# A second set of decay buffers for the linear attention, and the next group's decays computed inside the current one

**Profile.** The page is one execution under the profiler, slowest core; times in us unless marked ns, Lnnn a source line. Parts: engine busy times, 40 slices in busy tenths (PEclk is TensorE's granted clock), DMA queues, the critical chain, the costliest instruction groups (busy, mean ns, idle before and its releaser), DMA issues.

```text
span 2142.1 us, 49696 instructions
## 1 busy us (share of the span) xinstructions
PE 1771.3 (83%) x21464; PEld 1113.7 (52%) x21464; DVE 532.6 (25%) x1021; ACT 296.8 (14%) x594; POOL 172.7 (8%) x300
## 2 busy tenths in 40 slices
PE   3799877878699997899876499677769998878993
PEld 1679554445466664466443388444446664434551
DVE  0444456644200000000000644556320000000002
ACT  1232211211000000000001342212100000000001
POOL 4300000000000000000002230000000000000000
PEclk9799656788799999999998699657879999999997
DMA  8632233482056999999994494124817999999995
GB/s 284 179 120 74 74 99 99 144 325 102 16 201 258 370 410 411 408 393 399 408 415 172 132 230 135 60 85 145 334 56 295 389 401 409 416 407 409 406 410 210
DMA packets 122948, 551.00 MB, mean 257 GB/s; under 512 B 18498, under 2 KB 46436, under 8 KB 73732
## 3 DMA queue, kind: packets, MB, share of 16 engines
q1 hardware_dynamic: 91092, 487.85, 58.2%
q0 software_dynamic: 17424, 49.67, 8.2%
q10 hardware_dynamic: 14368, 12.59, 1.9%
HBM read 520.98 MB, written 29.07 MB: 257 GB/s over the span
## 4 chain that ended last, share of the span: by engine, by line
PE 62%; DMA 22%; DVE 8%; ACT 3%; issue 3%; SPq 1%; ACTq 0%; POOL 0%; DVEq 0%; POOLq 0%
PE ps L1899 20%; DMA arena<-in_w_down 17%; PE ps L1914 11%; PE ps L1661 8%; PE ps L1655 4%; PE ps L1820 4%; PE ps L1612 2%; PE ps L1699 2%; DMA dring<-in_w_mod 2%; PE ps L1755 2%; PE ps L1879 2%; PE ps L1720 2%; DMA arena<-in_w_up 1%; DVE arena L1301 1%; DVE arena L1334 1%
## 5 line engine op out<-in xcount | busy, mean ns | idle before, releaser
L1899 PE MATMUL ps<-arena 128*32 128x256 f32 x11264 | 649.0, 386 | 62.3 <-DMA arena<-in_w_gate 37.4
L1899 PEld LDWEIGHTS ps<-arena 128*32 128x32 f32 x11264 | 358.6, 111 | 337.2 <-DMA arena<-in_w_gate 55.3
L1914 PE MATMUL ps<-arena 128*32 128x256 f32 x5632 | 331.2, 384 | 29.9 <-DMA arena<-in_w_down 24.0
L1914 PEld LDWEIGHTS ps<-arena 128*32 128x32 f32 x5632 | 178.8, 111 | 159.2 <-issue 41.3
L1575 DVE TENSOR_TENSOR arena<-arena,ps 128x256 f32<-128x256 f32 x88 | 33.1, 418 | 803.8 <-ACT arena L994 803.8
L994 ACT ACTIVATE arena<-ps 128x256 f32<-128x256 f32 x88 | 29.0, 381 | 562.2 <-PE ps L1899 562.2
L1661 PE MATMUL ps<-hT_hi,sub_hi 128*128 128x512 f32 (+2 forms) x240 | 94.3, 393 | 7.2 <-DVE sub_lo L1190 6.4
L1612 PE MATMUL ps<-dring,scol 128*32 128x256 f32 x768 | 75.3, 533 | 23.5 <-DMA dring<-in_w_mod 23.5
L1190 DVE TENSOR_TENSOR sub_lo<-dring,sub_hi 128x768 fp32r<-128x768 f32 (+2 forms) x54 | 55.8, 1037 | 154.5 <-ACT sub_hi L864 154.5
L1569 DVE COPY arena<-ps 128x512 f32<-128x512 f32 x46 | 31.8, 691 | 248.9 <-PE ps L1879 248.9
L1661 PE MATMUL ps<-hT_lo,sub_hi 128*128 128x512 f32 (+2 forms) x240 | 93.6, 390 | 0.0
(11 more groups left out here) (245 smaller groups left out, 1743.6 us busy)
## 6 DMA issues: line engine op xcount, KB each, us to landing
arena<-in_w_gate SPq DMA_DIRECT2D x128, 1024.0 KB, 14.2
arena<-in_w_up SPq DMA_DIRECT2D x128, 1024.0 KB, 16.5
arena<-in_w_down SPq DMA_DIRECT2D x128, 1024.0 KB, 20.4
dring<-in_w_mod SPq DMA_DIRECT2D x48, 1024.0 KB, 5.5
dring<-in_w_in SPq DMA_DIRECT2D x12, 1536.0 KB, 11.4
yd<-arena ACTq DMA_DIRECT2D x176, 64.0 KB, 7.7
rows<-modd POOLq DMA_DIRECT2D x20, 512.0 KB, 5.8
dring<-in_w_out SPq DMA_DIRECT2D x4, 1536.0 KB, 8.3
```

Source lines behind the costliest of these rows:

```text
L1899: mm = pe.matmul(psum[j][32 * g:32 * g + 32, at:at + QW], xT3[:, kk, 32 * j:32 * j + 32], w[:, c * D + g * QW:c * D + (g + 1) * QW], start ...
L1914: mm = pe.matmul(psum[3 + j][32 * g:32 * g + 32, 0:QW], gT4[:, j, c, 32 * m:32 * m + 32], w[:, c * D + g * QW:c * D + (g + 1) * QW], start ...
```

**Timings so far.**

| quantity | value |
|---|---|
| median of 3 runs | 2145.73 us (2145.04 to 2151.86) |
| profiled execution | 2143.98 us, span 2142.1 us |
| TensorE (PE) busy | 1771.3 us, 83% |
| VectorE (DVE) busy | 532.6 us, 25% |
| ScalarE (ACT) busy | 296.8 us, 14% |
| chain that ended last | PE 62%, DMA 22%, DVE 8%, ACT 3% |
| L1771 (group outputs) | 96 matmuls, median 421 ns, first at 259.8 us, last at 1480.0 us |

**Task.**

```python
def gla_scan(q, k, v, log_g, s0):
    ...
    def step(state, inp):
        qc, kc, vc, gc = [t.astype(jnp.float32) for t in inp]
        cum = jnp.cumsum(gc, axis=2)
        o_inter = jnp.einsum('bhtd,bhde->bhte', qc * jnp.exp(cum), state)
        decay = jnp.exp(jnp.where(order_mask, cum[:, :, :, None, :] - cum[:, :, None, :, :], -jnp.inf))
        att = jnp.einsum('bhtd,bhsd,bhtsd->bhts', qc, kc, decay)
        o = o_inter + jnp.einsum('bhts,bhse->bhte', att, vc)
        end = cum[:, :, -1:, :]
        new_state = (jnp.exp(end[:, :, 0, :])[..., None] * state
                     + jnp.einsum('bhsd,bhse->bhde', kc * jnp.exp(end - cum), vc))
        return new_state, o
    ...

def gla_bidir(q, k, v, g_f, g_b, s_f, s_b):
    o_f, s_f_new = gla_scan(q, k, v, g_f, s_f)
    flip = lambda t: jnp.flip(t, axis=2)
    o_b, s_b_new = gla_scan(flip(q), flip(k), flip(v), flip(g_b), s_b)
    return o_f + flip(o_b), s_f_new, s_b_new
```

**Change tried.** There are two sets of the six buffers; the second takes the free end of `tmp` and of `hT`. The differences of group n+1 are computed by VectorE at the start of group n, its exponentials by ScalarE behind the key copy of group n, and its products with q and k by VectorE behind the masked scores of group n. The wait is now on `group_done` of two groups back. The end-of-tile factors in `stat` have two places. The steps of the neighbourhood attention are laid out anew: two (layer 0) or one (layer 1) ahead of the first group, then (1, 2, 1) or (1, 1, 0) per group, so that the tail has 6 steps in place of 8, or 3 in place of 4. The wait of TensorE for the scaled keys stands behind the taking of a bank.

```diff
@@ -254,7 +254,8 @@
         ca4 = cacc.rearrange("p (c s n) -> p c s n", c=2, s=2)
         hT3 = hT.rearrange("p (k t) -> p k t", k=KD)
         gout3 = gout.rearrange("p (t n) -> p t n", t=NT)
-        X64, X32, Qd, Kd, QI, KI = (tmp[:, i * T:(i + 1) * T] for i in range(6))
+        gla_sets = [[tmp[:, i * T:(i + 1) * T] for i in range(6)],
+                    [tmp[:, 6 * T:7 * T], tmp[:, 7 * T:8 * T]] + [hT[:, NT * NWID + i * T:NT * NWID + (i + 1) * T] for i in range(4)]]
         tb = sb("tb", [42, P])
 
         psum = [ctx.enter_context(nc.psum_tensor(f"ps{i}", [P, 512], F32)) for i in range(8)]
@@ -348,8 +349,14 @@
             return items[n * len(items) // of:(n + 1) * len(items) // of]
 
 
+        def na_ahead(l):
+            return 2 if l < DEPTH - 1 else 1
+
         def na_between(l):
-            return (1, 1, 2) if l < DEPTH - 1 else (1, 0, 1)
+            return (1, 2, 1) if l < DEPTH - 1 else (1, 1, 0)
+
+        def na_before_tail(l):
+            return na_ahead(l) + len(GROUPS) * sum(na_between(l))
 
 
         TAIL = 5
@@ -357,7 +364,7 @@
         def tail_steps(l):
 
             n = len(tiles_out(l)) * NH
-            at = len(GROUPS) * sum(na_between(l))
+            at = na_before_tail(l)
             return [(at + j, share(range(TAIL), j, n - at)) for j in range(n - at)]
 
         GROUPS = [(d, f) for d in range(2) for f in range(2)]
@@ -365,7 +372,7 @@
         def na_steps(l, n_g, stage):
 
             before, between, behind = na_between(l)
-            at = n_g * (before + between + behind) + (0, before, before + between)[stage]
+            at = na_ahead(l) + n_g * (before + between + behind) + (0, before, before + between)[stage]
             return range(at, at + na_between(l)[stage])
 
         def zbuf(n_g):
@@ -921,8 +928,12 @@
                         if n + 1 < len(lst):
                             na_exp(n + 1)
 
-                na_exp(0)
-                for n_g, (d, f) in enumerate(GROUPS):
+                def decays(n_g):
+
+                    if n_g >= len(GROUPS):
+                        return
+                    d, f = GROUPS[n_g]
+                    X64, X32, Qd, Kd, QI, KI = gla_sets[n_g % 2]
                     act.wait_ge(*past("diffs", l, d, f))
                     qs, ks = (1, 0) if d == 0 else (0, 1)
                     did(act.activation(KI, KI, ACT.Exp, scale=-1.0 / TAU), "kexp", l, d, f)
@@ -935,12 +946,17 @@
                     did(act.activation(Qd, Qd, ACT.Exp, scale=1.0 / TAU))
                     did(act.activation(QI, cum4[:, d, f, :], ACT.Exp, scale=1.0 / TAU))
                     endc = cum4[:, d, f, :].rearrange("p (t n) -> p t n", t=NT)[:, :, P - 1 if d == 0 else 0]
-                    did(act.activation(stat[:, 0:NT], endc, ACT.Exp, scale=1.0 / TAU), "factors", l, d, f)
-                    na(na_steps(l, n_g, 0))
+                    did(act.activation(stat[:, n_g % 2 * NT:(n_g % 2 + 1) * NT], endc, ACT.Exp, scale=1.0 / TAU), "factors", l, d, f)
+
+                na_exp(0)
+                decays(0)
+                na(range(na_ahead(l)))
+                for n_g, (d, f) in enumerate(GROUPS):
                     did(act.copy(kit.rearrange("p (t n) -> p t n", t=NT),
                                  full("kt", l, d, f)[:, :].rearrange("p (t n) -> p t n", t=NT)), "w_act", "kt", l, d, f)
-                    na(na_steps(l, n_g, 1))
-                    na(na_steps(l, n_g, 2))
+                    decays(n_g + 1)
+                    for stage in range(3):
+                        na(na_steps(l, n_g, stage))
 
                 def tail(part):
                     nt = len(tiles_out(l))
@@ -1304,7 +1320,7 @@
                 def na(steps):
                     for n in steps:
 
-                        before_tail = len(GROUPS) * sum(na_between(l))
+                        before_tail = na_before_tail(l)
                         mine = share(taps, n, before_tail) if n < before_tail else []
                         na_finish(n)
                         if n + 2 < len(lst):
@@ -1317,25 +1333,30 @@
                             tap(j, ct)
                         na_out(n)
 
-                na_max(0)
-                na_max(1)
-                own()
-                did(dve.memset(states[:, :], 0.0))
-                for n_g, (d, f) in enumerate(GROUPS):
-                    if n_g:
-
-                        dve.wait_ge(*past("group_done", l, *GROUPS[n_g - 1]))
-                    own()
+                def differences(n_g):
+
+                    if n_g >= len(GROUPS):
+                        return
+                    d, f = GROUPS[n_g]
+                    X64, X32, Qd, Kd, QI, KI = gla_sets[n_g % 2]
+                    if n_g >= 2:
+                        dve.wait_ge(*past("group_done", l, *GROUPS[n_g - 2]))
                     c = cum4[:, d, f, :]
-                    refs = ((X64, 128, 63 if d == 0 else 64), (X32, 64, 31 if d == 0 else 32),
-                            (Qd, 32, 15 if d == 0 else 16), (KI, 128, 127 if d == 0 else 0))
+                    refs = ((KI, 128, 127 if d == 0 else 0), (X64, 128, 63 if d == 0 else 64), (X32, 64, 31 if d == 0 else 32),
+                            (Qd, 32, 15 if d == 0 else 16))
                     for X, w, r in refs:
                         cv = c.rearrange("p (n w) -> p n w", w=w)
                         did(dve.tensor_tensor(X.rearrange("p (n w) -> p n w", w=w), cv,
                                               cv[:, :, r:r + 1].to_broadcast([P, T // w, w]), ALU.subtract))
                     own()
                     did(dve.tensor_scalar(Qd, Qd, CLAMP, -CLAMP, ALU.min, ALU.max), "diffs", l, d, f)
-                    na(na_steps(l, n_g, 0))
+
+                def scaled(n_g):
+
+                    if n_g >= len(GROUPS):
+                        return
+                    d, f = GROUPS[n_g]
+                    X64, X32, Qd, Kd, QI, KI = gla_sets[n_g % 2]
                     dve.wait_ge(*past("kexp", l, d, f))
                     did(dve.tensor_tensor(KI, KI, k3[:, f, :], ALU.mult), "kint", l, d, f)
                     dve.wait_ge(*past("factors", l, d, f))
@@ -1348,24 +1369,37 @@
                     did(dve.tensor_tensor(Qd, Qd, q3[:, f, :], ALU.mult))
                     did(dve.tensor_tensor(Kd, Kd, k3[:, f, :], ALU.mult))
                     did(dve.tensor_tensor(QI, QI, q3[:, f, :], ALU.mult), "scaled", l, d, f)
-                    na(na_steps(l, n_g, 1))
+
+                na_max(0)
+                na_max(1)
+                own()
+                did(dve.memset(states[:, :], 0.0))
+                own()
+                differences(0)
+                na(range(na_ahead(l)))
+                scaled(0)
+                for n_g, (d, f) in enumerate(GROUPS):
+                    differences(n_g + 1)
+                    na(na_steps(l, n_g, 0))
 
                     order = gla_order(d)
                     kv = full("kv", l, d, f)
                     for j in range(NT - 1):
                         own()
-                        t = order[j]
+                        t = n_g % 2 * NT + order[j]
                         for hh in range(2):
                             key = ("w_dve", "kv", l, d, f) if (j, hh) == (NT - 2, 1) else ()
                             r = slice(hh * DKP, (hh + 1) * DKP)
                             a0, a1 = (2 * j + hh) * DV, (2 * j + 2 + hh) * DV
                             did(dve.scalar_tensor_tensor(states[r, a1:a1 + DV], states[r, a0:a0 + DV],
-                                                         stat[r, t:t + 1], kv[r, t * DV:(t + 1) * DV], ALU.mult, ALU.add), *key)
+                                                         stat[r, t:t + 1], kv[r, order[j] * DV:(order[j] + 1) * DV], ALU.mult, ALU.add), *key)
                     for hh in range(2):
                         m = cst(f"causal{d}").rearrange("p (a n) -> p a n", a=1).to_broadcast([P, NT, P])
                         did(dve.tensor_tensor(ST[:, hh * 512:(hh + 1) * 512].rearrange("p (t n) -> p t n", t=NT),
                                               full("sc", l, d, f, hh)[:, :].rearrange("p (t n) -> p t n", t=NT), m, ALU.mult),
                             "w_dve", "sc", l, d, f, hh)
+                    na(na_steps(l, n_g, 1))
+                    scaled(n_g + 1)
                     na(na_steps(l, n_g, 2))
 
                 w = streams_out(l) * SEQ
@@ -1726,15 +1760,16 @@
                 for t in range(NT):
                     pe.wait_ge(*emptied("nv_t", l, t))
 
+                na(range(na_ahead(l)))
                 for n_g, (d, f) in enumerate(GROUPS):
-                    na(na_steps(l, n_g, 0))
+                    X64, X32, Qd, Kd, QI, KI = gla_sets[n_g % 2]
                     order = gla_order(d)
+                    b = take(pe, "kt", l, d, f)
                     pe.wait_ge(*past("kint", l, d, f))
-                    b = take(pe, "kt", l, d, f)
                     for t in range(NT):
```

(7 more changed lines are left out.)

**Effect.** Faster: a run takes 1.1% less time than it did.

The changed kernel took 2124.45 us (median of 4 runs, 2116.95 to 2129.65) against 2146.68 us before (4 runs). The ratio is 0.989, with a 95% interval of 0.9854 to 0.9925: 22 us faster by the medians where 71 us were forecast, and outside the range of 2040 to 2105 us.

A forecast was written before the change was run, and what follows sets the result against it. The prediction took a serial hand-over between groups, not any engine, to bound the attention stages. Gaps 61 us, less 15 given back, plus 25 for the clock: 71 us off 2145.7, so 2075 us, range 2040 to 2105.

The forecast's parts named there:

- the gaps go: Attention stages: the second buffer set removes TensorE's gaps, three of 11.5 us and three of about 9, 61 us.
- What bounds the stage: Attention stages: a serial hand-over between groups, not any engine; TensorE restarts 11.56 us later in layer 0.
- Give back 15 us: Attention stages: small waits for VectorE and ScalarE, which keep their order, would take back about 15 us.
- The clock, 25 us: TensorE in both attention stages: without gaps the clock stays up for part of the stage, saving an estimated 25 us.
- The strongest way to slower: Attention groups: next group's exponentials and differences hold up every step at low clock, about 2155 us; chance of slower 0.03.

**Why the prediction was wrong.**

The forecast was 2075 us, 71 us less than before; the kernel before took 2146.68 us and the changed one 2124.45, 22 us less (ratio 0.989). The step that failed is the central one, "the gaps go": that a second buffer set frees TensorE of its waits between the groups. In the two attention stages TensorE's idle time fell from 102.7 to 93.5 us only.

**What bounds the stage: right, but the gap was read too long.** A serial hand-over between groups did bound it: TensorE's scores, VectorE's taps and differences, ScalarE's decays and then a softmax exponential, with TensorE idle at the end. The forecast took the whole 11.56 us from TensorE's work in the chain to its next link (266.95 to 278.51 us) for a gap. In the first 2.5 us of it TensorE still did other matmuls; it stood for 9.10 us. The six large waits of the kernel before sum to 27.8 us in layer 0 and 20.7 in layer 1, 48.5 in all and not 61.

**"The gaps go", 61 us: wrong, and the main cause of the result.** The second buffer set took away the reason for which the differences waited, but not what TensorE waits for. The three large waits in the groups of layer 0 were 9.1 to 9.6 us each before and up to 9.2 after, together 27.8 and then 24.7 us; in layer 1 they grew from 20.7 to 25.3. Two things hold them together. ScalarE's program has the decays of the next group ahead of the softmax exponential of the step ahead; and three PSUM banks go round all jobs, so that the transposes of one step need the bank of the next step's score. In the changed kernel TensorE stood for 7.76 us before a step whose own exponential had been done 20 us earlier, since the next one's had not. With only these two items on ScalarE swapped the kernel took 2078.06 us (ratio 0.9697), and idle time fell to 54.3 us, 48.4 less than before. With ScalarE left as it was, and the scores of layer 1 given banks of their own, it took 2087.62 us (ratio 0.9757), and all waits of layer 1 for ScalarE were gone while those of layer 0 stayed. Either cut is enough (the second was made in layer 1 only); the wait needs both links. The forecast went by which work could overlap, and did not follow the banks through the new order of jobs. The kernel before had the same two links: there a score stood for 9.10 us for the bank of the score before it.

The Trainium skill, in "PSUM — Partial Sum Buffer", section "Engine vs sequencer instructions", says that the queues of ScalarE and VectorE are strictly first in, first out. The trace agrees with it: the score to be read was complete at 286.97 us and its maximum at 287.74, and its exponential began at 296.38 behind the decays.

**Where the time went.** The two profiled executions are 27.0 us apart. Of these, 23.1 lie in the two attention stages, 233.1 to 218.0 us and 162.5 to 154.5; 3.6 lie ahead of the first stage, where the change touches nothing. Of the 23.1 us, 9.2 are less idle time of TensorE, in layer 0 only; 13.8 are less busy time for the same work, that is clock. Taken in windows of 2 us, the busy time at a granted clock below 0.6 fell from 217.8 to 188.3 us; at the higher of the two levels, twice as fast, these 29.5 us of work would take about 15 us less, an estimate that fits the 13.8. The second set lets the scaled products run ahead: the wait of TensorE for the scaled keys in layer 0 fell from 4.0 to 1.1 us. The last group has no next one to prepare and is free of the large wait; the first group now has it, so there are still three in layer 0.

With the new layout of the softmax steps and one buffer set the kernel was at 0.9979 of the time before (0.996 to 0.9999), so the gain needs the second set. But that kernel had 84.2 us of TensorE's idle time, 9.3 less than the changed kernel, and 310.9 us of busy time where that had 279.0. Between these two the second set shows as a higher clock and not as less idle time; what raised the clock stays open.

**"Give back 15 us" for small waits: wrong kind.** No crowd of small waits came. The large ones stayed.

**The clock, 25 us: oversized here, and tied to the failed step.** The 25 us were an estimate that no run shows for this change: busy time fell by 13.8 us over both layers, and the mean granted clock of the stages hardly moved (0.65 to 0.66, and 0.63 to 0.65). The forecast held that it would stay up once the gaps were gone, and they were not. In layer 1 with separate banks they were: the clock was 0.81 and busy time 91.6 us, 27 below the 118.5 of the kernel before. With only ScalarE's order swapped the gaps went as well, and layer 1 had as little idle time (22.1 us, against 21.6 with separate banks), but the clock stayed at 0.69 and 0.65. So closing the gaps is not enough by itself.

The Trainium skill, in "TensorE: Matmul & The Clock Gate", section "HAM oscillation — how this bites in real kernels", tells of waits between dense pieces of work that throw TensorE back to the lower clock, and advises to restructure so that it stays up. Layer 1 with separate banks agrees with it (idle time from 44.0 to 21.6 us, clock from 0.65 to 0.81). Layer 1 with ScalarE's order swapped does not (idle time from 44.0 to 22.1 us, clock 0.65 as before).

**The strongest way to slower**, that the decays, put behind the key copy, hold up every step, had named a true piece: they do hold up the softmax exponential. Its price, 2155 us, was wrong: the held-up waits replaced old ones of like length and did not come on top, so the kernel was faster all the same.

**What to carry to other kernels.**

A second buffer set removes a wait only if the engine that idles was waiting for that buffer. When work is moved ahead in an in-order program, list what stands behind it in the same program, and for each of those what it frees: here an exponential that freed a PSUM bank. With a ring of banks shared by unlike jobs, a job depends on whatever took its turn one round earlier, so an added or moved job changes who waits for whom. The cheap remedies are to put the item that frees the bank first, or to give the jobs with a slow reader banks of their own.

**What the runs showed of the hardware that was not expected.**

- TensorE's clock was at different levels in two stretches alike in busy time. With ScalarE's softmax exponential ahead of the decays, the stretch from 1390 to 1420 us had TensorE busy 28.64 of 30.00 us at a granted clock of 0.50, the lower level of 1.2 GHz for all of it. With separate banks, the stretch from 1395 to 1425 us of the same stage had 27.85 of 30.00 us at 0.77. Busy us at the lower clock are longer for the same work, so the two are not equally dense: they hold 176 and 267 matmuls. What sent them apart stays open; the stage of the second had begun at a higher level (0.89 from 1335 to 1365 us).
- With the same order on ScalarE, moving VectorE's differences back by one softmax step cost 33 us (2111.62 for 2078.06 us). They then began 11.6 us later in one group of layer 0 (294.50 for 282.94 us), and TensorE's waits at the matmul that opens a group's scores, for its bank, grew from 3.5 to 44.7 us over both layers.
